# Attention scores: the low product of long key rows split over two row tiles of 64 rows

**Trace summary.** One profiled execution on the slowest core, in us unless ns is written; L12 is line 12 of the kernel. 1 busy time (PEld: TensorE's weight loads), 2 busy tenths in 40 slices (PEclk: granted clock), 3 DMA queues, 4 the chain that ended last, 5 costly groups with the idle time before them and its releaser, 6 DMA issues. The chain is left out here.

```text
span 1748.4 us, 28763 instructions
## 1 busy us (share of the span) xinstructions
PE 1622.7 (93%) x11514; PEld 1510.7 (86%) x11514; DVE 1123.7 (64%) x1862; ACT 668.5 (38%) x1293; POOL 451.7 (26%) x300
## 2 busy tenths in 40 slices
PE   5998998999999999989998979999999899999995
PEld 4887998887788787779998979999999899999985
DVE  6541423566777778644364577677777888888745
ACT  6211212455555565523243434333333333333222
POOL 1111121000000000002344444222124566666431
PEclk9999999999999999979999879999999899999997
DMA  9567432211101010226412313444455544444231
GB/s 330 159 191 256 104 82 91 65 49 33 45 29 41 26 29 29 66 83 200 151 37 73 114 56 87 134 134 134 150 157 188 210 134 140 137 142 143 95 122 73
DMA packets 201833, 197.46 MB, mean 113 GB/s; under 512 B 24741, under 2 KB 168209, under 8 KB 201665
## 3 DMA queue, kind: packets, MB, share of 16 engines
q1 hardware_dynamic: 198147, 186.46, 34.4%
q10 hardware_dynamic: 3558, 9.24, 1.4%
HBM read 145.94 MB, written 52.04 MB: 113 GB/s over the span
## 5 line engine op out<-in xcount | busy, mean ns | idle before, releaser
L1516 PE MATMUL gate_ps<-h_hi,gate_w_cut 128*128 128x344 f32 x768 | 225.6, 342 | 7.4 <-ACT gate_sum L1639 5.1
L2656 POOL TENSOR_TENSOR s_w_lo<-s_w_raw,s_w_hi 128x512 fp32r<-128x512 f32 x84 | 122.7, 1468 | 310.7 <-DVE s_w_raw L3141 253.1
L2400 ACT ACTIVATE s_w_hi<-s_w_raw 128x512 fp32r<-128x512 f32 x196 | 115.1, 624 | 181.1 <-DVE s_w_raw L3141 108.1
L2930 PE MATMUL ff_acc<-fq_hi,s_w_hi 128*128 128x258 f32 x784 | 159.7, 285 | 13.6 <-DVE yq L3282 7.3
L2930 PE MATMUL ff_acc<-fq_hi,s_w_lo 128*128 128x258 f32 x784 | 158.8, 284 | 0.0
L2930 PE MATMUL ff_acc<-fq_lo,s_w_hi 128*128 128x258 f32 x784 | 158.6, 284 | 0.0
L1516 PEld LDWEIGHTS gate_ps<-h_hi,gate_w_cut 128*128 128x128 f32 x768 | 140.3, 191 | 14.4 <-ACT gate_sum L1639 7.7
L3282 DVE TENSOR_TENSOR yq<-yq,ff_acc 128x516 f32<-128x516 f32 x180 | 122.3, 684 | 39.9 <-PE ff_acc L2930 37.6
L1707 DVE TENSOR_TENSOR p_lo<-pT,p_hi 128x512 fp32r<-128x512 f32 (+1 forms) x148 | 101.3, 685 | 66.8 <-ACT p_hi L1623 66.3
L1612 ACT ACTIVATE prob<-scores,bias 128x640 f32<-128x640 f32 (+7 forms) x192 | 106.0, 558 | 98.4 <-DVE bias L1680 51.9
L2930 PEld LDWEIGHTS ff_acc<-fq_hi,s_w_hi 128*128 128x128 f32 x784 | 122.3, 190 | 15.4 <-DVE s_w_lo L3149 8.2
(11 more groups left out here) (408 smaller groups left out, 4221.4 us busy)
## 6 DMA issues: line engine op xcount, KB each, us to landing
s_w_raw<-in_w_ff_dram SPq DMA_DIRECT2D x120, 256.0 KB, 4.6
fq_raw<-f_pairs SPq DMA_DIRECT2D x49, 516.0 KB, 6.9
wa_rest<-in_w_ada_dram SPq DMA_DIRECT2D x16, 1024.0 KB, 5.4
f_pairs<-f_stage SPq DMA_DIRECT2D x14, 1032.0 KB, 4.4
f_pairs<-f_stage SPq DMA_DIRECT2D x14, 774.0 KB, 7.5
gate_spill<-gate_sum SPq DMA_DIRECT2D x48, 172.0 KB, 1.9
gates<-gate_spill SPq DMA_DIRECT2D x16, 516.0 KB, 4.9
wa<-in_w_ada_dram SPq DMA_DIRECT2D x8, 1024.0 KB, 12.8
```

The source lines that it names most:

```text
L1516: last = pe.matmul(gps[:, 0:CH], gw_cut[:, 1 - u % 2, a, k], h[:, k, c * CH:(c + 1) * CH], start=(k == 0 and n == 0), stop=(k == KD - 1 an ...
L2400: act.activation(w_hi[s][:], w_raw[s][:], ACT.Copy).then_inc(ws_hi, 1)
L2656: pool.tensor_tensor(w_lo[s][:], w_raw[s][:], w_hi[s][:].bitcast(F32), ALU.subtract).then_inc(ws_lo_pool, 1)
L2930: last = pe.matmul(to[:, c], a, x[:, c * HQ:(c + 1) * HQ], start=(first and k == 0 and n == 0), stop=(k == len(xs) - 1 and n == 2), skip_g ...
```

**Old kernel.**

| what | value |
|---|---|
| time, median of 2 runs | 1755.53 us |
| time of the profiled execution | 1750.21 us |
| its span | 1748.4 us |
| TensorE busy (share of the span) | 1622.7 us (93%) |
| VectorE busy | 1123.7 us (64%) |
| ScalarE busy | 668.5 us (38%) |
| first and last score product of the stage | 286.2 us, 723.1 us |
| mean granted TensorE clock | 0.967 of full speed |

**Task.**

```python
s_c = jnp.einsum('nthgd,nbhd->nthgb', q, kv_cmp[:, :, 0]) * scale      # 16 compressed keys
p_c = masked_softmax(s_c, c_mask[None, :, None, None, :])
...
s_s = jnp.einsum('nthgd,nthkd->nthgk', q, kv_g[..., 0, :]) * scale     # selected keys
p_s = masked_softmax(s_s, s_mask[:, :, :, None, :])
...
s_w = jnp.einsum('nthgd,nshd->nthgs', q, kv_win[:, :, 0]) * scale      # window keys
p_w = masked_softmax(s_w, w_mask[None, :, None, None, :])
...
return gates[..., 0:1] * o_c + gates[..., 1:2] * o_s + gates[..., 2:3] * o_w
```

**Patch.** From 512 keys on, the keys of a row are cut into two halves, and each half has its scores in its own bank of the tile. Each half gets its high product over 128 rows. The low product is now over 64 rows only: the first half (and every shorter row, and the compressed keys) with `ql` and the keys in the head's own rows, the second half with copies of both in the other 64 rows. So `ql` gets a copy in the other rows (in place of the zeros), and `k_other` holds the high keys in the other rows. The compressed scores move to column 384 of the first bank. `k_other` lies where the pooled input `uT` lay, so `uT` is read back after the last score product instead of at the start of the stage. Maximum and exponent read both banks in one instruction.

```diff
+        k_other = buf.slabs(2, 4 * T * 4)("k_other", [P, 2, T], F32R)
...
             dve.scalar_tensor_tensor(ql[own, kv], qT[own, :, i * P:(i + 1) * P], SCALE, qd[own, kv].bitcast(F32),
-                                     ALU.mult, ALU.subtract).then_inc(qlo_ready, 1)
+                                     ALU.mult, ALU.subtract).then_inc(ql_made, 1)
+            dve.wait_ge(ql_made, KVH * i + kv + 1)
+            dve.tensor_copy(ql[other, kv], ql[own, kv].bitcast(F32)).then_inc(qlo_ready, 1)
...
-                    for kv in range(KVH):
-                        last = pool.memset(ql[rows_of(1 - kv), kv].bitcast(F32), 0.0)
-                    last.then_inc(zeroed_q, 1)
-                    pool.wait_ge(zeroed_q, 1)
...
+                            if (u, kk) == (14, 2):
+                                dve.wait_ge(tp_done, E_TOK[NB - 1] + 1)
+                                for kv in range(KVH):
+                                    for s in range(2):
+                                        dve.tensor_copy(k_other[rows_of(1 - kv), s], k_st[rows_of(kv), kv, s].bitcast(F32))
...
+        CMP_AT = 384
+
+        def key_parts(k0, k1):
+
+            half = (k1 - k0) // 2
+            return [(k0, k1)] if k1 - k0 < 4 * P else [(k0, k0 + half), (k0 + half, k1)]
+
+        def of_keys(ps, m):
+
+            if m < 4 * P:
+                return ps[:, 0:m], 1
+            return ps[:].rearrange("p (z c) -> p z c", z=2)[:, :, 0:m // 2], 2
...
-                    for g in range(4):
-                        sp.dma_start(uT[:, g], u_spill[g]).then_inc(u_back, 16)
...
+                    sp.wait_ge(scores_done, NUN * GRP)
+                    for x in range(4):
+                        sp.dma_start(uT[:, x], u_spill[x]).then_inc(u_back, 16)
...
-                    def product(dst, kv, g, keys, start, more):
+                    def high(dst, kv, g, keys, start):
                         pe.matmul(dst, qd[:, kv, g], keys, start=start, stop=False, skip_group_check=True)
-                        return pe.matmul(dst, ql[:, kv, g], keys, start=False, stop=not more, skip_group_check=True)
-
-                    def branch(ps, s, kv, g, k0, k1, masks):
-
-                        for c in range(k0, k1, 512):
-                            e = min(c + 512, k1)
-                            inside = [(at, m) for at, m in masks if c <= at < e]
-                            last = product(ps[:, c - k0:e - k0], kv, g, k_st[:, kv, s, c:e], True, bool(inside))
-                            for z, (at_key, m) in enumerate(inside):
-                                last = pe.matmul(ps[:, at_key - k0:at_key - k0 + P], identb[:], m[:], start=False,
-                                                 stop=(z == len(inside) - 1), skip_group_check=True)
+
+                    def low(dst, kv, g, keys, rows):
+                        pe.matmul(dst, ql[rows, kv, g], keys, start=False, stop=False, skip_group_check=True)
+
+                    def branch(ps, s, kv, g, first_key, last_key, masks):
+
+                        own, other = rows_of(kv), rows_of(1 - kv)
+                        parts = [(z * 512, k0, k1) for z, (k0, k1) in enumerate(key_parts(first_key, last_key))]
+                        for c, k0, k1 in parts:
+                            high(ps[:, c:c + k1 - k0], kv, g, k_st[:, kv, s, k0:k1], True)
+                        for c, k0, k1 in parts:
+                            if c == 0:
+                                low(ps[:, 0:k1 - k0], kv, g, k_st[own, kv, s, k0:k1], own)
+                            else:
+                                low(ps[:, c:c + k1 - k0], kv, g, k_other[other, s, k0:k1], other)
+                        for at_key, m in masks:
+                            for c, k0, k1 in parts:
+                                if k0 <= at_key < k1:
+                                    last = pe.matmul(ps[:, c + at_key - k0:c + at_key - k0 + P], identb[:], m[:], start=False,
+                                                     stop=True, skip_group_check=True)
                         return last
...
-                            product(ps[:, c0:c0 + NCB + 2], kv, k, kc_st[:, kv], whole, True)
-                            last = pe.matmul(ps[:, c0:c0 + NCB + 2], identb[:], cmask[:, i], start=False, stop=True,
+                            high(ps[:, CMP_AT:CMP_AT + NCB + 2], kv, k, kc_st[:, kv], False)
+                            low(ps[:, CMP_AT:CMP_AT + NCB + 2], kv, k, kc_st[rows_of(kv), kv], rows_of(kv))
+                            last = pe.matmul(ps[:, CMP_AT:CMP_AT + NCB + 2], identb[:], cmask[:, i], start=False, stop=True,
                                              skip_group_check=True)
...
+                        src, z = of_keys(ps, ((i if sel else min(i, WB)) + 1) * P)
+                        last = dve.tensor_reduce(bs[:, 1:2] if sel else bs[:, 2:3], src, AX.XY if z == 2 else AX.X, ALU.max, negate=True)
```

More of the change, by code:

```diff
@@ L725, in hybrid_step @@
         ql = at("ql", [P, KVH, GRP, P], F32R)
-        qhi_ready, qlo_ready, zeroed_q = sem("qhi_ready"), sem("qlo_ready"), sem("q_lo_zeroed")
+        qhi_ready, qlo_ready, ql_made = sem("qhi_ready"), sem("qlo_ready"), sem("q_lo_made")
         def split_q_hi(act, i, kv):
@@ L932, in _ @@
                     value_rest(NB - 1)
-                    pool.wait_ge(wc_used, 2 * NWC)
-                    pool.wait_ge(vlo_ready, NB)
-                    for kv in range(KVH):
-                        last = pool.memset(ql[rows_of(1 - kv), kv].bitcast(F32), 0.0)
-                    last.then_inc(zeroed_q, 1)
-                    pool.wait_ge(zeroed_q, 1)
                     cut_gate_lo(pool, 0)
@@ L1349, in _ @@
                                 keys_low(K_AT[u, kk])
+                            if (u, kk) == (14, 2):
[3 more added lines that the diff above has]
+                                        dve.tensor_copy(k_other[rows_of(1 - kv), s], k_st[rows_of(kv), kv, s].bitcast(F32))
                     take_unit(NU - 1)
-                    dve.wait_ge(zeroed_q, 1)
                     for kv in range(KVH):
@@ L1499, in _ @@
                                      state_win_kv[0, 2 * m:2 * m + 2].rearrange("n (g s) a h d -> s (n g) (a h d)", g=NPG)).then_inc(cw_loaded[m], 16)
+                    sp.wait_ge(scores_done, NUN * GRP)
+                    for x in range(4):
+                        sp.dma_start(uT[:, x], u_spill[x]).then_inc(u_back, 16)
                     for s in range(2):
                         sp.wait_ge(sum_out[s], 16 * (NGU // 2))
-                    sp.wait_ge(u_back, 16 * 4)
                 @block.tensor
@@ L1548, in scores @@
                             branch(ps, 1, kv, k, first, (i + 1) * P, [(i * P, causal)] + ([(first, behind)] if i >= WB else []))
-                            whole = i < WB
-                            c0 = WINDOW + P
-                            product(ps[:, c0:c0 + NCB + 2], kv, k, kc_st[:, kv], whole, True)
-                            last = pe.matmul(ps[:, c0:c0 + NCB + 2], identb[:], cmask[:, i], start=False, stop=True,
+                            high(ps[:, CMP_AT:CMP_AT + NCB + 2], kv, k, kc_st[:, kv], False)
+                            low(ps[:, CMP_AT:CMP_AT + NCB + 2], kv, k, kc_st[rows_of(kv), kv], rows_of(kv))
+                            last = pe.matmul(ps[:, CMP_AT:CMP_AT + NCB + 2], identb[:], cmask[:, i], start=False, stop=True,
                                              skip_group_check=True)
@@ L1608, in exps @@
                         act.wait_ge(bias_ready, job + 1)
[L1609 to L1612, removed]
+                        m = (i + 1) * P if sel else (min(i, WB) + 1) * P
+                        todo = [(1, *of_keys(ps, m), m, SEL)] if sel else [(2, *of_keys(ps, m), m, WIN),
+                                                                           (0, ps[:, CMP_AT:CMP_AT + NCB + 2], 1, NCB + 2, CMP)]
+                        for which, src, z, m, to in todo:
+                            dst = prob[:, k, to:to + m]
+                            last = act.activation(dst.rearrange("p (z c) -> p z c", z=2) if z == 2 else dst, src, ACT.Exp,
                                                   bias=bias[:, par, k, which:which + 1],
@@ L1675, in maxima @@
                         dve.wait_ge(scores_done, job + 1)
[L1676 to L1681, removed]
+                        src, z = of_keys(ps, ((i if sel else min(i, WB)) + 1) * P)
+                        last = dve.tensor_reduce(bs[:, 1:2] if sel else bs[:, 2:3], src, AX.XY if z == 2 else AX.X, ALU.max, negate=True)
+                        if not sel:
+                            last = dve.tensor_reduce(bs[:, 0:1], ps[:, CMP_AT:CMP_AT + NCB + 2], AX.X, ALU.max, negate=True)
+                        last.then_inc(bias_ready, 1)
                     def shares(n, pair):
@@ L1972, in _ @@
                     for k in range(4):
+                        act.wait_ge(u_back, 16 * 4)
```

(1 more changed line is left out.)

**After the run.** The edit cost 2.0% of the run time.

| | before | after |
|---|---|---|
| time, median of 2 runs | 1755.53 us | 1789.53 us (1785.23 and 1793.82) |
| ratio | | 1.0197, 95% interval 1.0167 to 1.0226 |
| time of the profiled execution | 1750.21 us | 1793.82 us |
| span of the profiled execution | 1748.4 us | 1792.0 us |
| TensorE busy in the span | 1622.7 us | 1666.8 us |

The account below looks back on a forecast made before the run. The prediction took TensorE to bound the score stage and summed 1755.5 - 17 (row tiles) + 1 (VectorE copy) + 8 (shape changes) = 1747.5 us. It forecast 1748 us, between 1733 and 1776.

Parts of the forecast that it names:

- row tiles that run side by side: Score products of rows reaching 512 keys: two low halves run at once, saving 2.1 us per head and block column, 17 us.
- the changes of array shape: Low products entering and leaving 64 rows: 384 changes, a quarter exposed at 0.08 us each, adding 8 us.
- the extra work of VectorE: VectorE copies each low query to the other rows, 16 times; the first stands before the first score, about 1 us.
- One reading under it: Score products of a 640-key row before the change: 0.22 + 0.22 + 0.14 + 0.14 = 0.72 us.
- the rival that it named: Low products: every change empties the array and shows 0.08 us, 31 us in all, ending at 1770.5 us; no separate chance given.
- the rest costs nothing: Four key copies and the later reload of the pooled input fall where TensorE does not wait for them; no time added.
- that TensorE passes its time on: Score stage: TensorE bounds it in fixed issue order, so shorter matmuls move its end earlier by nearly as much.

**Why the prediction was wrong.**

The prediction was 1748 us, between 1733 and 1776, with a saving of 17 us by row tiles that run side by side, 8 us for the changes of array shape, 1 us for the extra work of VectorE, and no term for the granted clock. The time was 1789.5 us against 1755.5 us.

**The main cause.** Every low product now goes to the 64-row shape of the array and back. These are 192 such visits, also where there is no second half to run beside. Between long products a visit costs 0.29 us: 0.09 us behind the last 128-row product and 0.20 us ahead of the next one. The 0.09 us come with a weight load in the open: over 128 rows the load of the low query starts 0.15 us ahead of its product, over 64 rows together with it. What makes up the 0.20 us is not shown. It is not the open weight load of the mask that follows: that load starts with the mask in the kernel before too, where the mask stands 0.23 us behind 512 columns. With all low products back over 128 rows and all else of the change kept, the kernel took 1764.7 us, so the shape is worth 25 of the 34 us.

**Right: the row tiles run side by side.** The two low products start within 0.01 us of each other, and a pair of 384 columns each takes 0.37 us, as long as one alone over 64 rows. The Trainium skill says in "TensorEngine Tiling (Array Packing)", Key Properties, that tiles work independently and that a change of tiling mode drains TensorE; the trace agrees with the first, with the 0.01 us between the starts, and the 0.29 us of a visit fit the second, though no row shows the draining itself. The saving of about 17 us was there: in the 80 long rows 80 x 0.29 = 23 us of visits came out as about 6 us more than before, by the distances between starts. One reading under it was too high: a selected row of 640 keys, counted at 0.72 us, takes 0.64 us in the trace of before without its mask. That is under 1 us over 8 such rows.

**Wrong: the size of the shape change.** The prediction took a quarter of 384 changes as exposed, at 0.08 us each, the exposed weight load that it read behind a transpose. By the trace nearly all are exposed. Summed, that is 80 long rows at 0.29 us (23 us), 48 shorter rows at 0.22 to 0.29 us (12 us) and 64 products over the compressed keys at 0.17 us (11 us): 46 us in place of 8. The whole rows bear this out: at full clock the 128 rows of score products sum to 96.0 us before and 124.5 us after, 28.5 us more, which is about 46 less the 17 saved. Even the rival that it named, every change exposed, stood at 31 us, since leaving costs 0.20 us between long products and not 0.08. The 112 visits without a partner are the clearest loss: with those back over 128 rows and the pairs kept, the kernel took 1768.2 us, 21 us less than the whole change. With every product kept and only the compressed low product moved next to the other low ones, so that a window row makes one visit instead of two and its short products stand at both ends, it took 1768.8 us, and a window row of 640 keys 0.91 us instead of 1.25 (1.07 in the kernel before).

**Wrong: the write on VectorE.** One microsecond was counted, for the first score only. Alone in the kernel before, a write of the other rows of the low query at each query block made it 1767.1 us against 1755.2, 12 us; 10 us is what stayed when the shape was put back. Both runs wrote zeros, which took 0.2 us more of VectorE than the copy of the change, so for the change itself they are upper ends. The write stands where the next maxima wait behind it: TensorE waited 11.8 us instead of 8.9 for exponents between 290 and 520 us, and between 290 and 740 us it was at half clock for 32 us, against 16 with the other VectorE work of the change alone. These 16 us more at half clock are 8 us of work at full clock; with the 3 us of waits they make up most of the 12 us. A long wait for exponents can have half clock behind it (with the write, 2.79 us of waiting until 413.5 us and a granted clock of 0.69 from 410 to 420 us), but not each time: in the kernel before, 2.54 us of waiting until 346.2 us had 1.00 from 340 to 360 us. Why the one and not the other, these runs do not settle.

**Right: the rest costs nothing.** The four key copies and the late read-back alone took 1754.8 us, the scores in two banks alone 1753.8 us, against 1755.2; the interval of both ratios holds 1.

**Wrong: no term for the clock.** About half of the loss is lost at half clock. Each run on record has its span and its mean granted clock. Span times clock is an estimate of its time at full clock, and the rest is what half clock cost. On average that is 1711 and 77 us for the two runs of after, and 1693 and 60 us for 35 runs of before: 18 us more at full clock and 17 us more lost at half clock. With the shape put back it is 1696 and 67 us, so of the 25 us of the shape some 15 are at full clock and 10 at half. In the traces, TensorE was at half clock for 50 us between 290 and 740 us after, 34 us with the shape put back, and 7 us before. So the half clock goes with the parts of the change; what sets it off is open.

**Wrong in part: that TensorE passes its time on.** The prediction held that a shorter matmul moves the end of the stage by nearly as much. The rows grew by 28.5 us, but the time at full clock from the first to the last score product grew by 18 us, from 432 to 450. TensorE also waits in this stage, and longer rows take up part of the waits: for exponents it waited 5.7 us between 290 and 520 us after, 8.9 before. Likewise the scores in two banks alone made the rows 4 us shorter, and the time of the kernel did not move clear of noise.

**What to carry to other kernels.**

Row tiles halve a product of 64 rows only for as long as the array stays in that shape: price a visit (here 0.29 us between long products, more than a 512-column product of 0.23 us) against half of the columns, and leave products without a partner in the shape of their neighbours. Put all small-row products of a step next to each other, with the shortest ones at the ends of the visit; here that took a row from 1.25 to 0.91 us. When a stage becomes slower, look at its granted clock too, and count what half clock costs apart from the work. And work of half a microsecond on an engine that looks 30% idle has to be placed in the chain that feeds the bound engine before it is called free.

**What the hardware showed that was not expected.**

Between long products, leaving the 64-row shape takes longer than entering it: 0.20 us against 0.09 us. With an 18-column product at each end of one visit, these products had no extra distance at all, 0.10 us against 0.11 us without a change of shape; what was left of the visit, 0.10 us, lay behind the pair of 320 columns inside it. And between 290 and 740 us TensorE counts as busy for 95% of the time before and 96% after, while half clock lasts 7 us in the one and 50 us in the other.
